# Start of a two-layer encoder: who loads the first norm's weights, and when the other first loads start

## The edit

ScalarE issues the load of the first `gpre` on its own queue, as its first instruction, with a semaphore of its own. GpSimd no longer issues it; it waits for piece 2 of `w_in` (the third piece) to land before it issues its nine remaining first loads and what follows them. In SyncE's queue the second half of x moves from behind piece 0 to behind piece 1.

```diff
-    gpre_loaded, gpost_loaded, glow_loaded = S("gpre_loaded"), S("gpost_loaded"), S("glow_loaded")
+    gpre_first, gpre_loaded, gpost_loaded, glow_loaded = S("gpre_first"), S("gpre_loaded"), S("gpost_loaded"), S("glow_loaded")
@@ SyncE
                 for j in range(4):
                     piece(P_IN + j, w_in[layer, 2 * j * P:2 * (j + 1) * P, :].rearrange("(k p) n -> p k n", p=P),
                           (2, IN_COLS))
-                    if layer == 0 and j == 0:
+                    if layer == 0 and j == 1:
                         load_x(1)
@@ GpSimd
             nc.gpsimd.memset(eps[:, :], EPS).then_inc(pad_ready, 1)
-            gains(gpre[:, :], attn_pre_g[0, :], gpre_loaded)
+            pool.wait_ge(piece_loaded[2], 16)
             gains(gq[:, :], q_norm_g[0, :], glow_loaded)
             gains(gkv[:, :], kv_norm_g[0, :], glow_loaded)
@@ ScalarE
+            act.dma_start(gpre[:, :], attn_pre_g[0, :].partition_broadcast(P)).then_inc(gpre_first, 16)
             act.wait_ge(pad_ready, 1)
             attention(0, 32)
@@ VectorE, junction()
-                dve.wait_ge(gpre_loaded, 16 * (number + 2))
+                dve.wait_ge(gpre_loaded, 16 * (number + 1))
@@ VectorE, attention()
-                        dve.wait_ge(gpre_loaded, 16)
+                        dve.wait_ge(gpre_first, 16)
```

## The computation

```python
D_MODEL = 1024; SEQ = 256; DEPTH = 2
IN_COLS = Q_LORA + KV_LORA + ROPE_DIM + POOL_WIDTH      # 960

def rms_norm(x, g):
    y = x * lax.rsqrt(jnp.mean(x * x, axis=-1, keepdims=True) + EPS)
    return y * g

for l in range(DEPTH):
    h = rms_norm(x, attn_pre_g[l])
    z = h @ w_in[l]                                     # 256x1024 @ 1024x960
    c_q, c_kv, k_rope, u_pool = jnp.split(z, splits, axis=-1)
    q  = einsum(rms_norm(c_q,  q_norm_g[l]),  w_uq[l])
    kv = einsum(rms_norm(c_kv, kv_norm_g[l]), w_ukv[l])
    ...
```

## The kernel as it stood

| what | value |
|---|---|
| median time, three runs | 1275.71 us |
| the profiled execution: time, span | 1273.07 us, 1271.3 us |
| TensorE busy over the span | 1206.7 us (95%) |
| VectorE, ScalarE, GpSimd busy | 315.5, 258.3, 39.9 us |
| chain that ended last | TensorE 82%, DMA 10%, VectorE 3%, ScalarE 2% |
| chain, `raw<-in_w_in` | 1% of the span |
| DMA in the first 40 us: SyncE's queue, GpSimd's queue | 7.98 MB, 3.15 MB |
| TensorE busy between 23 and 43 us | 20.00 us |
| loads at the start, SyncE's queue (KB) | x 512 a half, ident 64, `w_in` 960 a piece, `w_uq` 864, `w_ukv` 768 |
| loads at the start, GpSimd's queue (KB) | gpre 512, gq 192, gkv 128, bands 768, cs 128, mask 192, iota 48, consts 16, gpost 512, pool_w 4 x 16 |

### One profiled run, no edit

How to read it: one execution, slowest core, us unless ns; L and a number is a source line. 1 busy time by engine, 2 the same in 40 slices (tenths; PEclk the granted TensorE clock), 3 DMA queues, 4 the chain that set the end, 5 groups by cost and what they waited for, 6 DMA issues and landing times.

```text
span 1271.3 us, 17597 instructions
## 1 busy us (share of the span) xinstructions
PE 1206.7 (95%) x7286; PEld 637.1 (50%) x7286; DVE 315.5 (25%) x522; ACT 258.3 (20%) x429; POOL 39.9 (3%) x74
## 2 busy tenths in 40 slices
PE   4999999998997999999999999999999999999995
PEld 4887888886886443343334334323434333333331
DVE  4686545546675100010000101101010010100102
ACT  4475434435462100000000010010000000000001
POOL 2200000001300000000000000000000000000000
PEclk9999999999997999999999999999999999999997
DMA  8527555514558599999999999999999999999993
GB/s 310 186 67 263 200 198 198 198 61 146 208 235 357 184 342 368 417 414 417 415 417 413 416 419 412 419 416 413 417 414 417 414 416 419 411 419 416 413 413 120
DMA packets 103150, 419.48 MB, mean 330 GB/s; under 512 B 7392, under 2 KB 30192, under 8 KB 86688
## 3 DMA queue, kind: packets, MB, share of 16 engines
q1 hardware_dynamic: 100960, 412.05, 81.9%
q0 software_dynamic: 2112, 6.33, 1.5%
HBM read 417.30 MB, written 1.05 MB: 329 GB/s over the span
## 4 chain that ended last, share of the span: by engine, by line
PE 82%; DMA 10%; DVE 3%; ACT 2%; SPq 2%; issue 1%; DVEq 0%; ACTq 0%
PE bank L1868 28%; PE bank L1899 10%; PE bank L1495 8%; PE bank L1499 8%; PE bank L1498 8%; PE bank L1860 7%; PE bank L1889 4%; DMA ring<-in_w_gate_e 4%; DMA ring<-in_w_up_e 3%; PE bank L1818 3%; PE bank L1844 2%; DMA ring<-in_w_down_e 1%; DMA raw<-in_w_in 1%; SPq L600 1%; ACT piece_hi L763 1%; PE bank L1912 1%
## 5 line engine op out<-in xcount | busy, mean ns | idle before, releaser
L1868 PE MATMUL bank<-ring,xT 128*64 128x384 f32 (+1 forms) x2048 | 403.0, 545 | 1.1 <-DMA ring<-in_w_up_e 1.1
L1868 PEld LDWEIGHTS bank<-ring,xT 128*64 128x64 f32 x2048 | 141.5, 137 | 252.0 <-issue 247.4
L1899 PE MATMUL bank<-ring,aT_main 128*64 128x512 f32 x896 | 198.0, 595 | 2.3 <-DMA ring<-in_w_down_e 1.3
L1899 PEld LDWEIGHTS bank<-ring,aT_main 128*64 128x64 f32 x896 | 62.5, 137 | 127.7 <-issue 121.1
L1860 PE MATMUL bank<-ring,xT 128*32 128x384 f32 (+1 forms) x1024 | 106.9, 547 | 8.5 <-DMA ring<-in_w_up_e 5.4
L1422 DVE TENSOR_TENSOR facc<-facc,bank 128x512 f32<-128x512 f32 x32 | 22.0, 687 | 328.9 <-PE bank L1844 328.9
L1495 PE MATMUL bank<-hi,eT_hi 128*128 128x512 f32 x176 | 70.5, 400 | 1.7 <-DVE eT_lo L1266 1.7
L1499 PE MATMUL bank<-hi,eT_lo 128*128 128x512 f32 x176 | 68.8, 391 | 0.0
L1498 PE MATMUL bank<-lo,eT_hi 128*128 128x512 f32 x176 | 68.7, 390 | 0.0
L1860 PEld LDWEIGHTS bank<-ring,xT 128*32 128x32 f32 x1024 | 28.6, 109 | 74.5 <-issue 59.0
L1394 DVE COPY xT<-bank 128x384 f32<-128x384 f32 x8 | 4.5, 558 | 223.5 <-PE bank L1818 223.5
(11 more groups left out here) (235 smaller groups left out, 1246.8 us busy)
## 6 DMA issues: line engine op xcount, KB each, us to landing
ring<-in_w_down_e SPq DMA_DIRECT2D x112, 1024.0 KB, 19.6
ring<-in_w_gate_e SPq DMA_DIRECT2D x64, 1024.0 KB, 19.6
ring<-in_w_up_e SPq DMA_DIRECT2D x64, 1024.0 KB, 20.3
ring<-in_w_gate_e SPq DMA_DIRECT2D x64, 768.0 KB, 22.9
ring<-in_w_up_e SPq DMA_DIRECT2D x64, 768.0 KB, 18.2
raw<-in_w_gate_d SPq DMA_DIRECT2D x11, 1024.0 KB, 5.2
raw<-in_w_up_d SPq DMA_DIRECT2D x11, 1024.0 KB, 7.7
raw<-in_w_down_d SPq DMA_DIRECT2D x11, 1024.0 KB, 7.9
```

The source lines that it names most:

```text
L1868: last = mm(main[s][j * MAIN:(j + 1) * MAIN, 0:w], xt[:, k, 0:MAIN], piece[:, (2 * j + s) * w:(2 * j + s + 1) * w], start=(k == 0), stop=( ...
L1899: last = mm(D_MAIN[j * MAIN:(j + 1) * MAIN, :], aT_main[:, a:a + MAIN], piece[:, (k % 2) * D + j * BK:(k % 2) * D + (j + 1) * BK], start=( ...
```

## A guess before measuring

The prediction took the arrival of input weights to bound the kernel's start. It summed 3.2 + 1.35 + 0.2, about 4.7 us, less some 0.3, to forecast 1271.3 us, range 1269.4 to 1274.2.

## On the chip

New time over old: 0.9962, so close to no change.

| | before | after |
|---|---|---|
| median time | 1275.71 us (7 runs, 1273.84 to 1278.71) | 1270.92 us (7 runs, 1269.48 to 1271.47) |
| ratio to before | | 0.9962 (95% interval 0.9952 to 0.9973) |
| the profiled execution, span | 1271.3 us | 1267.9 us |
| piece 0 is rounded from | 12.21 us | 8.92 us |
| first product of `w_in` | 16.94 us | 13.65 us |

A forecast was written before the change was run, and what follows sets the result against it.

The forecast's parts named there:

- 3.2 us for piece 0: Kernel start: with GpSimd's loads out of the way, piece 0 lands near 9.0 us instead of 12.2, 3.2 us gained.
- two waits that would go: TensorE in the input projection: the 1.35 us wait before 22.87 us, at piece 1, and a later one of 0.2 us vanish.
- untidy landings: First loads: some 0.3 us taken off the summed gain of about 4.7 us for less tidy landings.
- gpre's new queue as neutral: Kernel start: gpre, issued earlier, lands no later than its 8.2 us, so transposes stay ahead of the rounding; no gain counted.
- The size of piece 0's landing: Kernel start: 2.1 MB ahead of piece 0's end, at 240 GB/s x 9 us = 2.16 MB, puts the landing near 9.0 us.
- piece 1 would land near 12 us: Input weights: piece 1 lands near 12 us instead of 18.8, ready by about 16, while TensorE works on piece 0 until about 18.
- nearly undiminished: Rest of the kernel: later loads follow TensorE and the expert stage begins earlier, so the gain of about 4.7 us reaches the end.
- The fear that gq and the tables would come late: At z: held loads land behind `w_uq` and `w_ukv`, TensorE waits some 8 us, about 1279 us; slower was given 0.04.

## Review

### Why the prediction held, and which of its steps missed

**The cause, as forecast.** The kernel got 4.8 us faster (1275.71 to 1270.92 us; ratio 0.9962, interval 0.9952 to 0.9973) because the first piece of input weights landed at 8.92 us instead of 12.21, once GpSimd's tables and norm weights no longer shared the DMA engines with it. The hold alone, with nothing else of the change, took 3.4 us off the start of the kernel and gave a ratio of 0.9974 (0.9963 to 0.9985); letting go one held table of 768 KB in the changed kernel delayed piece 0 by 2.18 us, a little more than the table's own transfer time of 1.9 us. Both show bytes in flight beside piece 0 as the main cause. Before the change, 1.15 MB of GpSimd's loads that nothing needed yet had moved by the time piece 0 was there.

**The sum.** The prediction took 3.2 us for piece 0 and 1.35 and 0.2 us for two waits that would go, less 0.3 us for untidy landings. The profiles show 3.29, 1.35 and 0.24, less 0.19 us for something that it had not named. TensorE starts these products at first every 0.40 us and later every 0.22; the faster pace came 4.5 us after the first product (13.65 to 18.2 us), and had come 3.7 us after it before (16.94 to 20.7). The profile's rows give a granted clock of 1.00 on both sides of that change of pace, so that it is the clock is likely by its size, but not shown. The last z of layer 0 came 4.64 us earlier.

**The step that missed: gpre's new queue as neutral.** The prediction asked of ScalarE's load of gpre only that it land no later than the old one (8.2 us), and gave all of the 3.2 us to the hold. With the hold alone piece 0 landed at 10.56 us, 1.65 us earlier than before and not 3.3 (the rest of its 3.4 us are the two waits that went, 1.35 and 0.24, and 0.25 us less for piece 0's twelve products); with gpre moved to ScalarE's queue as well and x left where it was, at 9.03. The prediction had no term for this; the runs give 1.2 to 1.5 us at piece 0 (9.03 against 10.56 with x behind piece 0, 8.92 against 10.12 with x behind piece 1). Alone, without the hold, the move gave next to nothing (ratio 0.9991, interval 0.9982 to 1.0; piece 0 at 12.43 us). So the two parts work together: hold 3.4 us, and with it ScalarE's queue another 1.3 to 1.8 us at the last z (39.76 against 38.45, and 39.66 against 37.88). Why a load on GpSimd's queue holds the piece back beyond its bytes stays open.

**The size of piece 0's landing was right by luck, through two errors that cancel.** It was worked out as 2.1 MB at the old kernel's 240 GB/s over the first 9 us. After the change the core had moved 2.4 MB when the piece was there, 0.3 MB more than the loads counted, and at a mean of 270 GB/s instead of 240.

**The second half of x.** That piece 1 would land near 12 us was right (by 11.89), but the new order was not needed for it to cost nothing: with x put back behind piece 0, piece 1 was rounded at 12.73 us, TensorE still did not wait for it, and the time was the same (0.9959, interval 0.9945 to 0.9972). Alone, the new order only moved the wait from piece 1 to piece 2, where it was 1.61 us (ratio 0.9997, interval 0.9987 to 1.0006).

**Does the gain reach the end?** The prediction let it through nearly undiminished, since all later loads follow TensorE. By the medians it does (4.8 us). In the two profiled executions only 3.4 us of 4.6 are left at the end (1271.3 - 1267.9), and most of the rest went at the end of layer 0's attention, where TensorE waits four times for 0.35 to 0.71 us: there the granted clock fell to 0.78 and 0.58, and nine groups of products took 3.51 us instead of 2.00. The four idle times are the same before and after, so they alone do not decide it. With the second half of x put back behind piece 0 the same stretch ran at 1.00 in 2.00 us (79.37 to 81.37), and so it did with the hold alone, while both of these had a stretch of 0.66 and 0.71 at 365 to 370 us, where neither before nor after has one. Whether such a fall is chance or belongs to a kernel is not shown: each kernel has one profile, and the fall at the end of attention stands in just the three kernels that have both the hold and the new order of x. The change and the change with x put back, whose falls stand at different places, have nearly the same ratio (0.9962 and 0.9959). The mean granted clock of whole executions does differ within one kernel, from 0.979 to 0.985 in the seven of after.

**The held loads landed in time.** The fear that gq and the tables would come late did not come true: VectorE used gq at 28.23 us, right behind z, and between 26 and 46 us neither VectorE nor TensorE waited for a DMA.

### What to carry to other kernels

At the start of a kernel, list the bytes that are in flight beside the first load that work waits for, whatever their queue; each MB of them costs about 2.5 us here at 400 GB/s (2.8 by the table's 2.18 us for 0.79 MB), and a wait on a landing ahead of those that are needed late takes them out of the way. Move small things that are needed early off the queue that is held, but do not expect anything of that alone. Before paying for a new order of loads, check which piece the engine will wait for next: a wait that is closed at piece 1 opens at piece 2 if the bytes ahead of that one are the same.

### What the runs showed of the hardware that was not expected

A 512 KB load of one row spread to 128 partitions landed at 6.35 us from ScalarE's queue, and at 8.98 to 9.41 us from GpSimd's with nothing else on that queue, issued 0.5 us later; the piece on SyncE's queue beside it landed 1.2 to 1.5 us later too, and SyncE's queue had then moved 0.4 MB more.

TensorE's pace has a share in the differences between the profiles of nearly the same kernel. The faster pace of the products of `w_in` (one every 0.22 us and not every 0.40) came 3.1 us after the first one in one execution (13.76 to 16.9, with the second half of x put back behind piece 0) and 4.5 us in another (13.65 to 18.2, the changed kernel); piece 0's twelve products took 4.08 and 4.77 us. After four short waits at the end of layer 0's attention the granted clock fell from the upper level, 2.4 GHz, in three of the eight profiles (to 0.50 of it at the lowest, which is 1.2 GHz) and stayed in five, with waits of nearly the same lengths in all (the longest 0.69 to 0.74 us); a fall cost 1.5 to 1.6 us. At granted 0.50 the products of probabilities and v start every 0.43 us and at 1.00 every 0.22, much the same step as that at the start, where the rows say 1.00 throughout. The Trainium skill ("TensorE: Matmul & The Clock Gate", Part 1) says that the default state is the slow one, that activity releases it, and that the point of the switch varies between runs of one kernel. The step at the start looks like such a release, but the rows of the granted clock do not show it, and with one profile of each kernel no run here shows the variation within one kernel.
